# Attention: the inverse row sums go onto a diagonal used to turn the probabilities, and the output's low part is formed later in a unit

## The diff under test

`normalise` no longer multiplies the whole row of probabilities by the inverse sum. It multiplies the identity by it, 128 columns wide, into one of two new tiles, and waits first until the turn of two units before has read that tile. `turn` is no longer a transpose against the identity but a plain matmul of the probabilities, in the type F32, with that diagonal. In VectorE's list `out_low` moves behind `prob_low`, `out_sum` and `gate_scale` of the next unit.

```diff
-        mask = sb("mask", [P, P])
+        mask, scale = sb("mask", [P, P]), sb("inv_diagonal", [P, 2, P])
...
                 for k, (c, cn, _) in enumerate(key_blocks(unit(n))):
-                    mm = pe.transpose(pp[0:cn, n % 2, k * P:k * P + nq], prob[0:nq, n % 3, c:c + cn], m.ident[0:nq, 0:nq])
+                    mm = pe.matmul(pp[0:cn, n % 2, k * P:k * P + nq], prob[0:nq, n % 3, c:c + cn], scale[0:nq, n % 2, 0:nq],
+                                   start=True, stop=True)
                 mm.then_inc(turn_done, 1)
...
             def normalise(n):
-                nq, _, nk, _ = extent(n)
+                nq = extent(n)[0]
                 x = n % 3
+                if n >= 2:
+                    dve.wait_ge(turn_done, n - 1)
                 dve.wait_ge(exp_done, n + 1)
                 dve.reciprocal(inv[0:nq, x:x + 1], total[0:nq, x:x + 1]).then_inc(inv_done, 1)
                 dve.wait_ge(inv_done, n + 1)
-                dve.tensor_scalar(prob[0:nq, x, 0:nk], prob[0:nq, x, 0:nk], inv[0:nq, x:x + 1], None,
+                dve.tensor_scalar(scale[0:nq, n % 2, 0:nq], m.ident[0:nq, 0:nq], inv[0:nq, x:x + 1], None,
                                   ALU.mult).then_inc(norm_done, 1)
...
                 if n < N:
                     normalise(n)
-                if n - 1 in group_of and n <= N:
-                    out_low(group_of[n - 1])
                 if 1 <= n <= N:
                     prob_low(n - 1)
                 if n in group_of:
                     out_sum(group_of[n])
+                if n in piece_of and n < N:
+                    gate_scale(piece_of[n])
+                if n - 1 in group_of and n <= N:
+                    out_low(group_of[n - 1])
                 if n >= N:
                     out_low(group_of[n])
-                if n in piece_of:
                     gate_scale(piece_of[n])
                 if n + 2 < N:
                     row_max(n + 2)
```

## What the kernel has to compute

```python
def fox_attention(q, k, v, c_q, c_k, q_pos):
    ...
    def attend(blk):
        qb, cqb, pb = blk
        s = jnp.einsum('bqhd,bkhd->bhqk', qb, k).astype(jnp.float32) * scale
        s = s + jnp.transpose(cqb, (0, 2, 1))[..., None] - c_kT[:, :, None, :]
        s = jnp.where((k_pos[None, :] <= pb[:, None])[None, None], s, NEG_INF)
        p = jax.nn.softmax(s, axis=-1)
        return jnp.einsum('bhqk,bkhd->bqhd', p.astype(v.dtype), v)
    ...
# in the layer, before and after it:
z = h @ w_in                       # q, k, v, forget values and the branch gates
gates = jax.nn.sigmoid(z[..., COL_GATE:].reshape(bn, L, N_BRANCH, D_MODEL))
proj = jnp.einsum('blnw,nwd->blnd', branches, w_branch)
merged = jnp.sum(gates.astype(proj.dtype) * proj, axis=2)
x = x + (merged @ w_out).astype(x.dtype)
```

## The kernel as it stood

| what | value |
| --- | --- |
| time, median of 3 runs | 1898.97 us (1897.72 to 1900.55) |
| profiled execution, its own time | 1898.35 us |
| its span in the profile | 1896.6 us |
| mean granted TensorE clock | 0.994 |
| PE (TensorE matmul) busy | 1849.6 us, 98% of the span |
| DVE (VectorE) busy | 1195.6 us, 63% |
| ACT (ScalarE) busy | 432.6 us, 23% |
| POOL (GpSimd) busy | 806.1 us, 43% |

### One profiled run, no edit

How to read it: one execution, slowest core, us unless ns; L and a number is a source line. 1 busy time by engine, 2 the same in 40 slices (tenths; PEclk the granted TensorE clock), 3 DMA queues, 4 the chain that set the end, 5 groups by cost and what they waited for, 6 DMA issues and landing times. The chain is left out here.

```text
span 1896.6 us, 28821 instructions
## 1 busy us (share of the span) xinstructions
PE 1849.6 (98%) x11323; PEld 1800.7 (95%) x11323; DVE 1195.6 (63%) x1820; ACT 432.6 (23%) x812; POOL 806.1 (43%) x461
## 2 busy tenths in 40 slices
PE   6999999999999999999999999999999999999997
PEld 6989999999989898989999999999999999999997
DVE  6788653888885645542673677557557557557556
ACT  4210122556551111140010231111111111111113
POOL 4434444333356446222232445625625525525530
PEclk9999999999999999999999999999999999999999
DMA  8634829576724454356441111101101101111102
GB/s 272 185 124 130 266 105 262 152 187 172 183 81 142 117 119 100 70 198 229 159 163 45 34 56 56 56 22 55 55 22 55 48 29 55 44 33 55 45 23 97
DMA packets 221949, 203.97 MB, mean 108 GB/s; under 512 B 58305, under 2 KB 200621, under 8 KB 221154
## 3 DMA queue, kind: packets, MB, share of 16 engines
q1 hardware_dynamic: 205650, 170.46, 31.7%
q10 hardware_dynamic: 16208, 32.25, 4.9%
HBM read 138.44 MB, written 59.77 MB: 105 GB/s over the span
## 5 line engine op out<-in xcount | busy, mean ns | idle before, releaser
L154 PE MATMUL bank<-act_hi,w_hi 128*128 128x364 f32 (+2 forms) x2544 | 847.8, 333 | 10.0 <-DVE act_lo L1483 5.2
L154 PE MATMUL bank<-act_lo,w_hi 128*128 128x364 f32 (+2 forms) x2544 | 837.7, 329 | 0.0
L154 PE MATMUL bank<-act_hi,w_lo 128*128 128x364 f32 (+2 forms) x2544 | 837.4, 329 | 0.0
L154 PEld LDWEIGHTS bank<-act_hi,w_hi 128*128 128x128 f32 x2544 | 479.6, 189 | 16.6 <-issue 9.9
L154 PEld LDWEIGHTS bank<-act_lo,w_hi 128*128 128x128 f32 x2544 | 479.3, 188 | 0.9
L154 PEld LDWEIGHTS bank<-act_hi,w_lo 128*128 128x128 f32 x2544 | 478.9, 188 | 0.0
L2771 DVE SCALAR_TENSOR_TENSOR conv<-up_raw,cw,conv 128x1090 f32<-128x1090 f32 x86 | 179.9, 2092 | 63.8 <-ACT up_raw L2657 33.5
L2454 POOL CAST w_hi<-w_raw 128x1024 fp32r<-128x1024 f32 x44 | 47.5, 1079 | 356.9 <-PE bank L154 351.8
L154 PE MATMUL bank<-ffn_hi,down_hi 128*128 128x364 f32 (+2 forms) x528 | 173.9, 329 | 0.8 <-DVE up_raw L2805 0.8
L154 PE MATMUL bank<-ffn_lo,down_hi 128*128 128x364 f32 (+2 forms) x528 | 172.9, 328 | 0.0
L154 PE MATMUL bank<-ffn_hi,down_lo 128*128 128x364 f32 (+2 forms) x528 | 172.7, 327 | 0.0
(11 more groups left out here) (302 smaller groups left out, 2463.1 us busy)
## 6 DMA issues: line engine op xcount, KB each, us to landing
w_raw<-in_w_up SPq DMA_DIRECT2D x44, 512.0 KB, 3.8
w_raw<-in_w_in SPq DMA_DIRECT2D x42, 512.0 KB, 4.7
gate<-gate_scratch ACTq DMA_DIRECT2D x24, 544.0 KB, 4.0
w_raw<-in_w_down SPq DMA_DIRECT2D x22, 512.0 KB, 3.2
gate_scratch<-gate_out ACTq DMA_DIRECT2D x48, 182.0 KB, 2.7
w_raw<-in_w_branch SPq DMA_DIRECT2D x12, 512.0 KB, 4.2
kh<-kh_scratch SPq DMA_DIRECT2D x16, 336.0 KB, 7.2
kl<-kl_scratch SPq DMA_DIRECT2D x16, 336.0 KB, 8.2
```

The source lines that it names most:

```text
L154: mm = pe.matmul(out, w(k), x(k)[:, c0:c0 + cn], start=first and k == ks[0] and n == 0, stop=last and k == ks[-1] and n == 2)
```

## Timing with the edit

Run time went up by 1.4%.

| | before | changed |
| --- | --- | --- |
| time, median of 4 runs each | 1898.35 us (1896.43 to 1900.55) | 1925.49 us (1924.03 to 1928.02) |
| ratio | | 1.0144, 95% interval 1.0130 to 1.0158 |
| span of the profiled execution | 1896.6 us | 1926.2 us |
| PE busy | 1849.6 us | 1884.2 us |
| DVE busy | 1195.6 us | 1178.1 us |

A forecast was written before the change was run, and what follows sets the result against it. The prediction took TensorE to bound the attention, busy 249.6 of 261.0 us. It summed 1899 + 32 for the turn's doubled records - 8 for waits won back = 1923 us, between 1914 and 1931.

The forecast's parts named there:

- 8 us of its waits won back: TensorE in the attention: VectorE's shorter multiply and moved low output part win back 8 of 11.4 us idle.
- The step from the three plain matmuls at L1285: Six records there, 0.33 us per 364 columns, taken to mean an estimated 0.115 us per 128-column record, two per turn.
- The term of +32 us: Turn on TensorE: records double at an unchanged price, about 300 more at 0.11 us, 24 old ones being narrower.
- The multiply was to shrink: Normalising multiply on VectorE, 72 times: from 0.75 us to about 0.29 us, gaining VectorE some 30 us.
- The low part of the output: VectorE's slow step, 2.61 us in one unit, would no longer stand ahead of the probabilities' low part, shortening TensorE's waits.
- The way to the other side: Turn's plain matmul costs as little as the transpose, only waits shrink: 1891 us; faster by over 0.2% given 0.03.

## Afterwards

### Why the prediction was right, and which step of it was not

The forecast was 1923 us, from 1898.97 us, 32 us more work on TensorE and 8 us of its waits won back, so 24 us more; measured were 27.1 us more, 1925.49 us.

**The main cause.** The turn of the probabilities became a plain F32 matmul, which occupies TensorE twice as long as the transpose, and TensorE was already busy 249.6 of 261.0 us in the attention. The kernel before with nothing changed but this took 1925.81 us, 27.8 us over its 1898.03; the changed kernel with nothing but this undone took 1895.47 us. The effect is shown from both sides, and the cost is that of the matmul, not of the diagonal.

**How the cost could be read beforehand.** The trace records a transpose of 128 columns once and a plain F32 matmul twice, each record of 128 columns holding TensorE for 0.11 us, in the turns before as in those after. The step from the three plain matmuls at L1285 (six records, 0.33 us for each 364 columns) to the turn held: 624 records instead of 312. The term of +32 us was 2.6 us short of PE's added busy time, 34.6 us: by the turns of eight blocks a record takes 0.112 us now and took 0.108 us, so the 288 wide turns alone are an estimated 33.4 us more (576 x 0.112 less 288 x 0.108), and the 24 narrow ones come on top. At the granted clock of 1.00 that the stretches of these turns show, the 2.4 GHz level, 0.11 us is about two cycles for each of the 128 columns, so four for the two records. The Trainium skill, FP8 and Floating Point Precision, section "TensorE Precision Notes", says that true FP32 takes 4 passes through the array. The trace agrees in cost: an F32R matmul of 364 columns is recorded once and the next follows after 0.167 us (at 405.12, 405.29 and 405.46 us in the changed kernel), a plain F32 one takes 2 x 0.33 us, four times as much. But it shows two records, not four.

**What was won back, and by whom.** The prediction said that VectorE's lighter and reordered work would win back 8 us of TensorE's 11.4 us of waits; it gave no working for the 8. In the changed kernel 5.4 us of them are left, so 6 us were won. The size was near, but by luck, for the credit was wrong. With only the turns lengthened and VectorE's work and order left as they were, the waits fell to 4.5 us. The likely reason is that a TensorE that comes later to VectorE's results finds more of them ready. With the long turns in place, the whole of VectorE's part is worth nothing that can be measured (1925.49 against 1925.81 us); with transposes kept it is worth 2.6 us (ratio 0.9989, 0.9979 to 0.9998). Work on TensorE and relief from VectorE were added up as if each had its own effect; the two win the same waits, and they count once.

**Why VectorE's part is worth so little.** One term of it was mis-sized, and the other won waits that came back elsewhere.

- The multiply was to shrink from a median of 0.75 us to 0.29 us. Its median is 0.51 us, and the 72 of them fell by only 13 us, from 53.3 to 40.4 us, not by 30. With the output's low part put back ahead they took 35.9 us, so a part of the shortfall is the new order's. The median is explained by GpSimd, as far as times can show: it is released by the row maximum, and adds its mask just when the normalising behind it starts. In the changed kernel the timeline shows a diagonal with such a mask beside it and one without (VectorE first, then GpSimd):

```profile
408.17 0.51 DVE L882 TENSOR_SCALAR inv_diagonal<-ident,row_stats 128x128 f32<-128x128 f32 x1
...
410.70 0.29 DVE L882 TENSOR_SCALAR inv_diagonal<-ident,row_stats 128x128 f32<-128x128 f32 x1
```

```profile
408.13 0.88 POOL L643 TENSOR_TENSOR nck<-nck,mask 128x128 f32<-128x128 f32 x2 [0.70 <-DVE row_stats L869]
```

- The low part of the output was 2.61 us in one unit, ahead of the low part of the probabilities. Moving it behind takes away all of TensorE's 7.2 us of waits for that low part, but in the kernel before with this order alone the waits ahead of the turn rose from 2.0 to 7.3 us, and the time fell by 1.2 us (ratio 0.9991, 0.9981 to 1.0001, not clear of no change). The step was slow for what ran beside it: its median is 0.41 us, and the one of 2.61 us ran beside a split of the weights by GpSimd of 2.59 us. With the step moved, a normalising multiply of 128 columns took 2.49 us beside such a split, and TensorE waited for that. VectorE's list is one line, so whatever step is held there holds back the result behind it.

**The way to the other side** was a plain matmul as cheap as the transpose, one record each, with 1891 us. The turns of eight blocks, 1.95 us against 1.03, exclude it.

**What stays open.** Which of the 2.6 us, with transposes kept, belong to the diagonal and which to the order is not told apart: the order alone gave 1.2 us, within its uncertainty. The mean granted clock of the attention's stretch was 0.98 before and 0.99 after; in pieces of 5 us from 310 to 640 us, the time times the missing share of the clock comes to an estimated 5.1 us before and 3.5 us in the changed kernel. The pieces below full clock stand behind idle time of TensorE, as 325 to 330 us before (0.66, so part of it at 1.2 GHz, behind a wait of 2.2 us). So under 2 us of the difference between these two executions can be clock, and none of the loss. But the same sum is 0 to 5.1 us in the profiled executions of the four other kernels, as much as VectorE's whole part is worth, so only the medians of many runs can speak for 1.2 or 2.6 us. That GpSimd's work is what lengthens VectorE's steps is read from the times alone; no run took it away.

### What to carry to other kernels

Folding a scale into the identity of a transpose makes it a real matmul, and in F32 it cost TensorE double here; before moving work from an idle engine to the one that sets the time, price the new form by how often a plain F32 matmul is recorded in the same trace. When the bounding engine gets more work, part of its waits goes by itself, so don't credit those waits to the relief of another engine as well. A wait that vanishes at one result need not be won: look whether it has turned up in front of the next. And before moving a slow step, look at what runs beside it; the slowness may stay at its place in time and fall on another step.

### What the runs showed of the hardware

A small operation of VectorE can last as long as a large one of GpSimd that runs beside it. In the changed kernel with transposes put back, VectorE and then GpSimd:

```profile
522.95 2.49 DVE L881 TENSOR_SCALAR inv_diagonal<-ident,row_stats 128x128 f32<-128x128 f32 x1
```

```profile
522.98 2.37 POOL L659 TENSOR_TENSOR w_lo<-w_raw,w_hi 128x1024 fp32r<-128x1024 f32 x1
```

A multiply of 128 columns, recorded with 0.29 us where no operation of GpSimd ran beside it, is recorded here with 2.49 us; its end, 525.44, is within 0.1 us of the end of GpSimd's split of the weights, 525.35. The Trainium skill, SBUF — State Buffer, section "SBUF: two separate sides", calls the port pair that the two engines share an exclusive lock, held for a whole instruction by whichever starts first; for an operation of VectorE with one input it says this of a mode that takes both ports, and no run shows in which mode the multiply ran. The trace agrees that the shorter operation lasts as long as the longer one, but VectorE's record begins 0.03 us ahead of GpSimd's, so it doesn't show the one that started first to win. No run took GpSimd's work away, so the lock is argued from these times, not shown.

The weight loads of the turn are recorded with a median of 140 ns for the transposes and 192 ns for the plain matmuls. They overlap the matmuls, and the distance between records, 0.11 us, is the same for both.
